# Attention stage: denominator copies moved one step later on VectorE, and the waits of the value product gathered ahead of its loop

## The edit

On VectorE the denominator copies of the half before, `sums(n - 1)`, move from step 0 of half `n`, where they stood ahead of the reciprocal of half `n - 2`, to step 1, behind that step's mask additions. On TensorE the waits of `values` for numerators and denominators of the half before move ahead of the loop over the two heads: both heads' copies must be done before the first head's product, while before each head waited for its own.

```diff
@@ -3142,12 +3142,12 @@
                     p, g, j = soft_units[k]
                     a = query_columns(g, j)
                     pe.wait_ge(s.exped, 2 * k + 2)
+                    if j == 0 and p + g:
+                        pe.wait_ge(s.num, 2 * (2 * p + g))
+                        pe.wait_ge(s.sums, 2 * (2 * p + g))
                     if k == 0:
                         pe.wait_ge(s.ctc, 1)
                     for e in range(2):
-                        if j == 0 and p + g:
-                            pe.wait_ge(s.num, 2 * (2 * p + g) - 1 + e)
-                            pe.wait_ge(s.sums, 2 * (2 * p + g) - 1 + e)
                         mm = pe.matmul(po[:, e, a:HALF], v[:, j, p, 64 * e:64 * e + 128], PT[:, 2 * (k % 3) + e, a:HALF],
                                        start=(j == 0), stop=(j == G * g + G - 1))
                     mm.then_inc(s.pv, 1)
@@ -3329,10 +3329,10 @@
                                 dve.wait_ge(s.soft, 2 * k + e + 1)
                                 b = pw[:, (2 * k + e) % 3, a:a + P]
                                 nc.vector.tensor_tensor(b, b, early, ALU.add).then_inc(s.early, 1)
-                        if j == 0 and n:
-                            sums(n - 1)
                         if j == 0 and n >= 2:
                             reciprocals(n - 2)
+                        if j == 1 and n:
+                            sums(n - 1)
                         if n == H - 1 and j == 4:
                             for a in range(2):
                                 dve.wait_ge(s.fhi, a + 1)
```

## The computation

```python
def fox_attention(q, k, v, log_f, q_g, k_g):
    ...
    c = jnp.cumsum(log_f.astype(jnp.float32), axis=1)
    ...
    def one_block(args):
        q_i, c_i, blk = args
        logits = jnp.einsum('bhqd,bhkd->bhqk', q_i, kt) * scale + (c_i[..., :, None] - ck[:, :, None, :])
        qpos = blk * Q_BLOCK + jnp.arange(Q_BLOCK)
        logits = jnp.where(kpos[None, :] <= qpos[:, None], logits, -jnp.inf)
        p = jax.nn.softmax(logits.astype(jnp.float32), axis=-1)
        return jnp.einsum('bhqk,bhkd->bhqd', p, vt)
```

## Baseline

| what | value |
|---|---|
| median of 3 runs | 2537.72 us (2536.95 to 2538.38) |
| profiled execution: its own time, its span | 2537.72 us, 2535.6 us |
| TensorE (PE) busy | 2338.1 us, 92% of the span |
| VectorE (DVE) busy | 1268.4 us, 50% |
| ScalarE (ACT) busy | 781.9 us, 31% |
| value products (L3151) | 192 matmul records, from 2187.8 to 2335.5 us |

### One profiled run, no edit

The page is one execution under the profiler, slowest core; times in us unless marked ns, Lnnn a source line. Parts: engine busy times, 40 slices in busy tenths (PEclk is TensorE's granted clock), DMA queues, the critical chain, the costliest instruction groups (busy, mean ns, idle before and its releaser), DMA issues. The chain is left out here.

```text
span 2535.6 us, 26295 instructions
## 1 busy us (share of the span) xinstructions
PE 2338.1 (92%) x10746; PEld 1748.7 (69%) x10746; DVE 1268.4 (50%) x1866; ACT 781.9 (31%) x1238; POOL 139.1 (5%) x127
## 2 busy tenths in 40 slices
PE   6999988779899999999999899978697999898999
PEld 3445853567788878788878578965476977453887
DVE  3779529365644324244433474137646185674411
ACT  3101122532333322244322442333443233244310
POOL 0000000300000000000000000044200000022000
PEclk9999988959999999999999999989998999799999
DMA  7440028013233333234333221000212110102332
GB/s 256 159 131 25 16 68 324 1 60 120 78 96 96 100 97 92 86 95 130 92 100 97 78 53 48 18 1 26 72 41 84 35 35 27 55 15 54 111 92 58
DMA packets 272911, 204.15 MB, mean 81 GB/s; under 512 B 17650, under 2 KB 252458, under 8 KB 271864
## 3 DMA queue, kind: packets, MB, share of 16 engines
q1 hardware_dynamic: 257772, 186.31, 24.2%
q0 software_dynamic: 3136, 10.25, 1.2%
q10 hardware_dynamic: 11884, 5.91, 0.9%
HBM read 175.26 MB, written 26.01 MB: 79 GB/s over the span
## 5 line engine op out<-in xcount | busy, mean ns | idle before, releaser
L1941 PE MATMUL bk_in<-h_part,w_part 128*128 128x512 f32 x2112 | 485.1, 392 | 9.5 <-DVE h_part L2229 6.7
L1941 PEld LDWEIGHTS bk_in<-h_part,w_part 128*128 128x128 f32 x2112 | 398.2, 189 | 95.6 <-DVE h_part L2229 7.1
L2027 ACT ACTIVATE w_part<-w_raw 128x1024 fp32r<-128x1024 f32 (+1 forms) x136 | 154.4, 1136 | 548.4 <-PE bk_in L1941 315.9
L2164 DVE TENSOR_TENSOR w_part<-w_raw,w_part 128x1024 fp32r<-128x1024 f32 (+1 forms) x136 | 179.2, 1318 | 226.4 <-ACT w_part L2027 226.3
L1941 PE MATMUL bk_out<-hid_part,w_part 128*128 128x512 f32 x1056 | 244.5, 394 | 7.6 <-DVE hid_part L2240 7.6
L1941 PEld LDWEIGHTS bk_out<-hid_part,w_part 128*128 128x128 f32 x1056 | 200.9, 190 | 51.0 <-DVE hid_part L2240 8.4
L990 PE MATMUL fr_ps<-arena,work 128*128 128x512 f32 x384 | 168.9, 601 | 5.1 <-DMA work<-in_w_in 5.1
L3666 PE MATMUL fo_ps<-fo_hi,fo_part 128*128 128x512 f32 x512 | 161.8, 394 | 10.9 <-DVE fo_lo L3710 10.9
L2501 PE MATMUL bk_in<-h_part,sj_part 128*128 128x512 f32 x576 | 135.4, 396 | 6.8 <-DVE h_part L2252 5.7
L990 PEld LDWEIGHTS fr_ps<-arena,work 128*128 128x128 f32 x384 | 73.6, 193 | 96.7 <-issue 90.9
L2911 PE MATMUL aj_ps<-h_part,aj_part 128*128 128x512 f32 x576 | 137.9, 400 | 0.0
(11 more groups left out here) (563 smaller groups left out, 3332.4 us busy)
## 6 DMA issues: line engine op xcount, KB each, us to landing
w_raw<-in_w_ffn_in SPq DMA_DIRECT2D x88, 512.0 KB, 3.8
work<-in_w_mod SPq DMA_DIRECT2D x24, 1024.0 KB, 8.1
w_raw<-in_w_ffn_out SPq DMA_DIRECT2D x32, 704.0 KB, 4.6
work<-in_w_in SPq DMA_DIRECT2D x25, 512.0 KB, 3.8
w_raw<-in_w_in SPq DMA_DIRECT2D x20, 512.0 KB, 3.8
w_raw<-in_w_out SPq DMA_DIRECT2D x16, 512.0 KB, 4.1
work<-in_w_out SPq DMA_DIRECT2D x8, 1024.0 KB, 7.0
kept_mix<-work SPq DMA_DIRECT2D x12, 512.0 KB, 2.6
```

The costliest lines, as they stand in the source:

```text
L1941: mm = pe.matmul(bank, w_part[:, n % 2, a, k, :], moving(b, k), start=(first and k == 0 and j == 0), stop=(last and k == kt - 1 and j == 2))
L2027: nc.scalar.activation(w_part[:, n % 2, 0, 0:kt, :], w_raw[:, n % 2, 0:kt, :], ACT.Copy)\
L2164: nc.vector.tensor_tensor(w_part[:, n % 2, 1, 0:kt, :], w_raw[:, n % 2, 0:kt, :], f32(w_part[:, n % 2, 0, 0:kt, :]), ALU.subtract).then_in ...
```

## Timing with the edit

Run time went up by 0.67%.

The changed kernel takes 2554.99 us as a median of 4 runs (2550.0 to 2555.48) against 2537.34 us of the kernel before (2533.79 to 2538.38, 4 runs). The ratio is 1.0067 with a 95% interval of 1.0050 to 1.0085: 17.65 us slower. The range of the prediction ended at 2551 us.

A forecast was written before the change was run, and what follows sets the result against it. TensorE was taken to bound the attention stage; six late value products, 1.4 + 1.7 + 1.7 + 1.9 + 1.9 + 1.5 = 10.1 us with little recovered, gave 2547.5 us, range 2543 to 2551, slower with chance 0.86.

The forecast's parts named there:

- TensorE bounds the stage and the copies had no slack: Attention stage, about 150 us: TensorE busy all 15.00 us from 2200 to 2215 us; copies end 2201.42, product starts 2201.38.
- Maxima and, with g = 0, mask additions now go first; the six delays sum to 10.1 us: VectorE, step 1: later copies delay value products 1.4, 1.7, 1.7 us into g = 1 and 1.9, 1.9, 1.5 into g = 0.
- The gathered waits cost at most one copy, inside these delays: TensorE ahead of the head loop: waiting for both heads costs at most one copy, already within the 10.1 us.
- A waiting TensorE loses only the wait: Attention stage: any TensorE wait is added to the end unless a later wait absorbs it; no clock term.
- The strongest way to no loss, fewer waits for exponentials: Attention stage: earlier additions remove TensorE's 6.7 us of exponential waits and copies overlap better, giving about 2536 us; within 0.2% chance 0.10.

## Review

### Why the prediction was wrong

The main cause of the 17.65 us: VectorE copies the softmax denominators out of the accumulators too late. At six of the seven changes from one half to the next, these copies end 1.8 to 1.9 us after TensorE could start the value product that overwrites their source, which is 11.2 us of new waits. Besides, TensorE runs at half clock (0.50) at the beginning of the three later halves with g = 0, those with the first 512 query columns, which costs about 2.3 us at each. TensorE has two idle stretches there, the wait for an exponential and the wait for the copies. With products that nobody reads put into both, and with the copies as late as ever, the granted clock stayed at 1.00 and the loss fell from 17.65 us to 6.9 us.

The prediction of 2547.5 us said slower and why, but its range ended at 2551 us. Step by step:

- *TensorE bounds the stage and the copies had no slack.* This held. The profile before had them end at 2201.42 us beside a product that started at 2201.38 us into a half with g = 1, and 0.33 us ahead of the product into a half with g = 0 (2227.71 and 2228.04 us); after, the product waits for them at six of the seven changes.
- *Maxima and, with g = 0, mask additions now go first; the six delays sum to 10.1 us.* The trace has 11.2 us. Into a half with g = 0 the forecast was 1.9 us and the waits were 1.91 us. The last of them was 1.91 us too, where the forecast had 1.5 us because no maxima are left there: the additions wait for the scores of step 1 in any case (0.83 us at the first, 1.76 us at the last), so the missing maxima gain nothing. Into a half with g = 1 the forecast was 1.4 us and twice 1.7 us, and 1.80 to 1.81 us came; at the first, VectorE waited 0.40 us for the scores of the maxima, which the sum took as ready. The last half does not wait for the copies, as said; one wait of 0.36 us for the second head's numerators is left there.
- *The gathered waits cost at most one copy, inside these delays.* This held for the waits: with the copies moved and the waits left in the loop the six waits were 7.0 us, not 11.2 us, which is 0.7 us at each change, the length of one copy (0.68 us). That kernel lost 12.9 us, not 17.65 us. With the gathered waits alone, the copies in their old place, the kernel lost 3.8 us by another way: 2.2 us are waits for the second head's numerators, and the products behind three of them ran at the low clock.
- *A waiting TensorE loses only the wait.* The sum took this for granted, and this is the step that failed. The sum held no term for the clock, though the profile before showed a fall at its last such place (0.51 from 2304.40 to 2307.90 us, after a wait of 1.52 us). In the changed kernel all three halves with g = 0 start at 0.51, and their first value product takes 3.46 to 3.58 us, not 1.96 us. From the scores of step 1 to the next scores it is, at the first of them, 7.68 us (2222.56 to 2230.24) against 3.42 us before (2226.94 to 2230.36): 4.26 us, of which 1.91 us are the wait and 2.35 us the clock. The term left at nothing came to 7.0 us in the stage, 5.3 us more than the kernel before lost in this way. With the waits of 11.2 us alone the time would have been about 2548.5 us by an estimate, inside the range.
- *The strongest way to no loss, fewer waits for exponentials.* They did not fall away: seven waits, 6.7 us before and 6.9 us after.

The Trainium skill, in "TensorE: Matmul & The Clock Gate" (section "What's actually happening"), describes a gate with two states, 2.4 GHz and half of it, set by how busy TensorE was lately. The trace agrees: at the first of the three places the granted clock is 1.00 up to 2222.6 us, 0.50 from 2223.0 to 2229.4 us and 1.00 again from 2229.8 us on, and the low stretch follows idle time. The section "HAM oscillation — how this bites in real kernels" of the same page shows a kernel whose TensorE waits for data between bursts, long enough that each next burst starts throttled. Here the clock falls behind waits of 1.29 to 1.50 us for the exponential: at the first place the scores take 1.93 us, not 1.08 us, and the value product after them 3.46 us.

In the profiled executions 15.7 us of difference lie in the stage. The six changes with waits make 16.4 us of it: 11.2 us are the waits, and the rest is near the clock of the three falls, 7.0 us (30.86 us against 28.55 us with both idle stretches filled, at the first), less 1.7 us that the kernel before lost at its one fall. The beginning of the stage is 1.0 us shorter than before, with the clock rising earlier, and the end 0.3 us longer. In the medians 10.7 us came back with both idle stretches filled, and the loss that was left, 6.9 us, has an interval of about 5 to 11 us (ratio 1.0021 to 1.0044), so which part is the larger one is not settled; that the clock is a large one is. That the clock weighs more in the medians than in the profiled execution fits the runs of the changed kernel itself: with a mean granted clock of 0.949 to 0.951 they took 2554.67 to 2555.48 us, with 0.953 they took 2548.38 and 2550.0 us. The profile is of the run of 2548.38 us; where the others lost more no trace shows.

What stays open is which of two idle stretches makes the clock fall. In the changed kernel the low stretch begins behind the wait of 1.29 us for the exponential, which was there before, and ahead of the wait for the copies, so in that half the copies' wait did not start the fall; it lies inside the low stretch. In the two kernels that had only one of the two edits the scores behind the exponential's wait still took 1.08 us, and the first slow product was the value product behind the second wait. Filling the copies' waits alone removed two of the three falls in the trace and 5.5 us of the loss; filling the exponential's wait alone, in the kernel before, changed nothing measurable (ratio 0.9998, 0.9989 to 1.0007). So the added idle time brings falls, but why a wait of 1.29 us is followed by one in the changed kernel and by none in the kernel before is not shown, and falls were counted in one execution of each kernel. The changed kernel with only the exponential's wait filled was not run.

### What to carry to other kernels

When a copy frees an accumulator that the bounding engine is about to overwrite, its place in the copying engine's queue is on the critical path, even where that engine is half idle on average. Put ahead of it only what ends before the bounding engine gets there, and let each consumer wait for its own copy. When a change adds waits of one or two microseconds to TensorE, add a term for the clock behind them, read from the profile where a like wait already made it fall.

### What the runs showed of the hardware

Adding 15 products that nobody reads took 10.7 us off the loss of the changed kernel in the medians. Waits of 1.29 and 1.30 us left the clock at 1.00 at two places in the kernel before, and waits of 1.29 us were followed by 0.51 at the same two places in the changed kernel; even extra waits of about 0.6 us a little behind that one, which came with the gathered waits alone, were followed by a product of 3.24 to 3.62 us. The length of one wait alone does not tell whether the clock falls.
